# Two-layer encoder on one core: the second block of the embedding gate computed tile by tile

## The chip, the core and the metric

One core of a Trainium2 chip runs the whole program. The metric is the device time of one execution in microseconds (us); several executions are timed and the median counts.

## What is computed

The input is 256 tokens of 1024 features in float32. Two layers run in sequence. Each has a mixer (a gated linear recurrence in layer 0, chunked attention in layer 1), a mixture of 32 experts, and a gated embedding. The change lies in the gated embedding of both layers, and in what comes directly behind it: the norm ahead of the query, key and value projections in layer 0, the final norm in layer 1.

```python
def rmsnorm(x, g):
    y = x * lax.rsqrt(jnp.mean(x * x, axis=-1, keepdims=True) + EPS)
    return y * g

def reference(...):
    for i in range(DEPTH):
        if i == N_A_LAYERS:
            kv = rmsnorm(x, kv_norm) @ w_kv
            ...
        h = rmsnorm(x, norm_mix[i])
        ...
        x = x + mix
        x = x + hier_moe(rmsnorm(x, norm_ffn[i]), ...)
        x = x + (p[i] @ ple_w_proj[i]) * jax.nn.sigmoid(rmsnorm(x, norm_ple[i]) @ ple_w_gate[i])
    return rmsnorm(x, final_norm)
```

## The kernel before

The program is written engine by engine; each engine has its own instruction list in a fixed order, and semaphores tie the lists together. The order of the work is thus the order of the code. The 256 tokens are two **tiles** of 128 (NT = 2). The residual stream lives in `xs` (SBUF) or in `acc` (PSUM, two tiles of 1024). `pb` is four further PSUM banks of 512 columns.

Dense products run as three fp32r products: the weight block of 1024 x 512 and the activations are each split into a high and a low part. ScalarE (ACT) makes the high parts of the weights (`high`, L394), VectorE (DVE) the low parts (`low`, L403), in eight **pieces** per block; the buffers hold eight pieces, so a piece of the next block waits until the same piece of this block is used (`piece_used`, or the end of the block for the eighth). `by_token` (L1352) gives each piece to tile 0 and tile 1 in turn; `by_feature` (L1331) is the form for queries and keys. Weight blocks are called ("b", n): 0 and 1 are the two halves of layer 0's gate, 2 is the first half of the queries, 3 the first half of the keys. Layer 1's gate is ("c", 0) and ("c", 1).

A gated embedding (`embed`) works by column halves j of 512 and tiles t:

- TensorE transposes the stream, then multiplies block 0 into banks 0 and 1 and block 1 into banks 2 and 3 (L1360).
- ACT takes the sigmoid of each bank with the reciprocal root of the norm as scale (L805); DVE multiplies by the projected embedding (L1179) and adds the stream from `acc` (L1180) into `xs`. In layer 1 DVE also multiplies by the final gain into `fin` (L1183).
- For the norm that follows, ACT sums the squares of each half (`half_squares`, L585), DVE makes the mean (L897 for the first halves, L890 for the sum), ACT the root (L627, with a small activation at L575 ahead that brings in the square root's table), DVE the reciprocal (L901). All of them but the squares take both tiles in one instruction.
- Layer 0: DVE writes the scaled stream `hn` (L913), one instruction per tile; TensorE first copies `xs` to `acc` (`inject`, L1278), then transposes `hn` into banks 2 and 3 (`transposes_in_turns`, L1311), of which b = 0 and 1 come ahead of the query product and b = 2 and 3 behind its pieces 0 and 2. Each bank is then split by ACT (`turned_high`, L603) and DVE (`turned_low`, L924), once for the queries and once for keys and values. The first four pieces of ("b", 2) are split by ACT between the sigmoids and the first half's squares (FIRST), the last four behind the root (REST); DVE does REST behind all of `turned_low`.
- Layer 1: DVE scales tile 0 of `fin` (L1266), ACT tile 1 (L880), and SyncE (SP) stores the two tiles (L517).

The experts between the two embeddings stream 32 x 3 blocks of 2 MB each per layer through a ring of eight buffers.

## Time and profile before

| | us |
|---|---|
| median of 3 runs | 1298.13 |
| lowest, highest | 1297.55, 1302.13 |
| the profiled execution, own time | 1297.17 |
| its span in the trace | 1295.4 |
| busy: TensorE, VectorE, ScalarE | 890.0, 376.9, 329.6 |
| mean DMA rate | 353 GB/s |

The profiled execution is one of its own; what it measures on top of the span (1.8 us) lies outside the traced instructions. Its time stands 1.0 us below the median. All positions below are microseconds from the start of the span. Layer 0's embedding ends and the query product starts between 637 and 678; layer 1's embedding and the store are from 1263 to the end.

### The profile page before, as it was taken

Reading aid. Unit: us, or ns where it says so; the run is one execution under the profiler, and the core shown is the slowest. Engines: PE = TensorE matmul, PEld = TensorE weight load, DVE = VectorE, ACT = ScalarE, POOL = GpSimd, SP = SyncE. Lnnn points to the kernel's source line nnn. Section 1 sums busy time; section 2 is a strip of 40 time slices with the busy share of each in tenths; the row PEclk is TensorE's granted clock in tenths of the full one; section 3 lists DMA queues with packets and bytes.
Section 4 is the critical chain, followed back from the end, with each engine's and each line's share of the span. In section 5 each row is a group of like instructions: output and inputs, shape, how many; then the busy total and the mean of one; then the engine's idle time right before and its main releaser. Section 6 shows DMA issues by size and latency. Waiting matters only on the chain.

```text
span 1295.4 us, 20718 instructions
## 1 busy us (share of the span) xinstructions
PE 890.0 (69%) x8789; PEld 605.7 (47%) x8789; DVE 376.9 (29%) x893; ACT 329.6 (25%) x692; POOL 13.3 (1%) x29
## 2 busy tenths in 40 slices
PE   7988986465566566565879779755755656365576
PEld 5977754233334233243669657433423334233345
DVE  5756532010112111111654564310111101110135
ACT  6654341010001001000755654200100110010026
POOL 1000000000000000000000000000000000000000
PEclk9989999797879788798979889997978879887898
DMA  9833689999999999999964335899999999999981
GB/s 352 296 143 130 229 362 428 427 424 429 427 427 424 427 427 427 427 426 403 359 216 163 130 130 208 348 427 427 429 428 429 429 429 429 429 427 427 426 348 49
DMA packets 58187, 457.36 MB, mean 353 GB/s; under 512 B 9321, under 2 KB 11905, under 8 KB 33537
## 3 DMA queue, kind: packets, MB, share of 16 engines
q1 hardware_dynamic: 55344, 453.37, 85.1%
q10 hardware_dynamic: 2768, 2.88, 0.8%
q8 instruction: 61, 1.00, 0.3%
q14 instruction: 14, 0.11, 0.0%
HBM read 455.19 MB, written 1.05 MB: 352 GB/s over the span
## 4 chain that ended last, share of the span: by engine, by line
PE 45%; DMA 41%; DVE 6%; ACT 4%; issue 2%; SPq 0%; DVEq 0%; ACTq 0%
DMA ring<-in_moe_w_up_dram 39%; PE pb L1596 11%; PE pb L1360 8%; PE pb L1340 7%; PE pb L1612 4%; PE pb L1567 4%; PE acc L1379 3%; PE acc L1621 3%; DMA ring<-in_ple_w_gate_dram 2%; DVE work L1142 1%; DVE work L1147 1%; ACT work L773 1%; DVE w_lo L403 1%; DVE hT_lo L924 1%; PE pb L1661 1%
## 5 line engine op out<-in xcount | busy, mean ns | idle before, releaser
L1596 PE MATMUL pb<-ring,work 128*32 128x256 f32 x3968 | 292.4, 459 | 245.5 <-DMA ring<-in_moe_w_up_dram 244.6
L1596 PEld LDWEIGHTS pb<-ring,work 128*32 128x32 f32 x3968 | 160.2, 131 | 371.9 <-issue 328.9
L1612 PE MATMUL pb<-ring,work 128*32 128x256 f32 x2048 | 123.8, 382 | 77.0 <-DVE work L1147 75.6
L1142 DVE TENSOR_TENSOR work<-work,pb 128x128 f32<-128x128 f32 x64 | 23.7, 371 | 514.2 <-ACT work L773 514.2
L773 ACT ACTIVATE work<-pb 128x128 f32<-128x128 f32 x64 | 17.7, 277 | 489.8 <-PE pb L1596 489.8
L403 DVE TENSOR_TENSOR w_lo<-ring,w_hi 128x512 fp32r<-128x512 f32 x176 | 114.8, 691 | 66.7 <-ACT w_hi L394 66.5
L1612 PEld LDWEIGHTS pb<-ring,work 128*32 128x32 f32 x2048 | 64.9, 109 | 135.8 <-DVE work L1147 78.2
L394 ACT ACTIVATE w_hi<-ring 128x512 fp32r<-128x512 f32 x176 | 104.4, 631 | 90.8 <-PE pb L1340 41.1
L778 ACT ACTIVATE work<-pb 32x256 f32<-32x256 f32 x128 | 47.7, 373 | 184.6 <-PE pb L1612 183.1
L1151 DVE COPY work<-pb 32x256 f32<-32x256 f32 x128 | 54.3, 424 | 136.0 <-PE pb L1612 135.2
L1621 PE MATMUL acc<-work 128*128 128x512 f32 x128 | 58.7, 601 | 17.3 <-DVE work L1151 17.3
L1360 PE MATMUL pb<-w_hi,hT_hi 128*128 128x512 f32 x160 | 64.2, 401 | 6.0 <-DVE hT_lo L924 2.8
L1567 PEld LDWEIGHTS pb<-work,hn 128*128 128x128 f32 x512 | 61.0, 196 | 14.9 <-issue 13.4
L1567 PE MATMUL pb<-work,hn 128*128 128x128 f32 x512 | 61.7, 280 | 6.0 <-issue 6.0
L1360 PE MATMUL pb<-w_lo,hT_hi 128*128 128x512 f32 x160 | 63.0, 394 | 0.0
L1360 PE MATMUL pb<-w_hi,hT_lo 128*128 128x512 f32 x160 | 63.0, 393 | 0.0
L1340 PE MATMUL pb<-hT_hi,w_hi 128*128 128x256 f32 x192 | 55.2, 287 | 4.8 <-ACT hn L674 2.9
L1340 PE MATMUL pb<-hT_hi,w_lo 128*128 128x256 f32 x192 | 55.1, 287 | 0.0
L1340 PE MATMUL pb<-hT_lo,w_hi 128*128 128x256 f32 x192 | 55.0, 286 | 0.0
L1137 DVE TENSOR_TENSOR work<-pb,gains 128x512 f32<-128x512 f32 x32 | 22.1, 692 | 89.9 <-PE pb L1567 89.9
L1621 PEld LDWEIGHTS acc<-work 128*128 128x128 f32 x128 | 23.0, 189 | 47.5 <-ACT work L778 24.5
L1340 PEld LDWEIGHTS pb<-hT_hi,w_hi 128*128 128x128 f32 x192 | 37.6, 196 | 5.8 <-ACT hn L674 3.0
(229 smaller groups left out, 916.3 us busy)
## 6 DMA issues: line engine op xcount, KB each, us to landing
ring<-in_moe_w_down_dram SPq DMA_DIRECT2D x64, 2048.0 KB, 28.4
ring<-in_moe_w_gate_dram SPq DMA_DIRECT2D x62, 2048.0 KB, 32.4
ring<-in_moe_w_up_dram SPq DMA_DIRECT2D x62, 2048.0 KB, 34.4
ring<-in_a_w_in_dram SPq DMA_DIRECT2D x7, 2048.0 KB, 16.9
ring<-in_ple_w_gate_dram SPq DMA_DIRECT2D x4, 2048.0 KB, 17.3
ring<-in_w_kv_dram SPq DMA_DIRECT2D x4, 2048.0 KB, 25.8
ring<-in_a_w_o_dram SPq DMA_DIRECT2D x2, 2048.0 KB, 18.8
parked<-in_moe_w_gate_dram SPq DMA_DIRECT2D x2, 2048.0 KB, 13.3
```

The costliest lines, as they stand in the source:

```text
L394: act.activation(w_hi[:, k % SPLIT_BUFS], piece(key, u), ACT.Copy).then_inc(hi_ready, 1)
L403: dve.tensor_tensor(w_lo[:, at], piece(key, u), w_hi[:, at].bitcast(F32), ALU.subtract).then_inc(lo_ready, 1)
L778: act.activation(y_sb[at:at + SLOTS, 256 * g:256 * g + 256], pb[SLOTS * g:SLOTS * g + SLOTS, 3, 0:256], ACT.Copy).then_inc(done[layer], 1)
L1142: dve.tensor_tensor(hid.rearrange("p (c a) -> p a c", c=COLS), silu.rearrange("p (a c) -> p a c", c=COLS), pb[:, 2, P:2 * P].rearrange("p ...
L1151: last = dve.tensor_copy(y_sb[at:at + SLOTS, 256 * g:256 * g + 256], pb[SLOTS * g:SLOTS * g + SLOTS, 3, 0:256])
L1340: last = pe.matmul(pb[:, banks[m // 2], SEQ * (m % 2):SEQ * (m % 2) + SEQ], w[:, P * m:P * m + P], x_t[:, c], start=c == 0 and m % 2 == 0 ...
L1360: last = pe.matmul(pb[:, banks[t], :], x_t[:, c, P * t:P * t + P], w, start=c == 0 and i == 0, stop=c == NC - 1 and i == 2)
L1379: last = pe.matmul(acc[:, t, BANK * m:BANK * m + BANK], x_t[:, c, P * t:P * t + P], w, start=False, stop=True, skip_group_check=True)
L1567: last = pe.matmul(pb[:, j, P * c:P * c + P], hn[:, t, 4 * j + c], pick[:, t].rearrange("p e s -> p (e s)"), start=t == 0, stop=t == NT - 1)
L1596: last = pe.matmul(pb[SLOTS * g:SLOTS * g + SLOTS, 2, 0:256], xg[:, c, at:at + SLOTS], both[:, :, cut:cut + P], start=c == 0, stop=c == NC ...
L1612: last = pe.matmul(pb[SLOTS * g:SLOTS * g + SLOTS, 3, 0:256], hidT[:, SLOTS * c:SLOTS * c + SLOTS], ring[:, s_down, cut:cut + 256], start= ...
L1621: last = pe.matmul(acc[:, t, BANK * j:BANK * j + BANK], pick_gT[:, P * t:P * t + P], y_sb[:, BANK * j:BANK * j + BANK], start=False, stop= ...
```

## The change

In both embeddings, block 1 of the gate goes through tile 0 completely, then through tile 1 (`by_tile`), so that bank 2 is complete halfway through the block. Mean, root and reciprocal are made per tile. ACT loads the square root's table for tile 0, then the sigmoid's again (a small activation at L821) for tile 1's sigmoid, then the square root's again. In layer 0 the copy to `acc` and the transposes of b = 0 and 1 go by tiles, tile 1's scaled stream is written in two halves, the remaining transposes come behind pieces 0 and 1, and the splits of ("b", 2) are cut into 3 and 5 pieces on ACT and 2 and 6 on DVE. In layer 1 tile 0 is scaled and stored as soon as its norm is known, and tile 1 is scaled half by ACT and half by DVE. Nothing that is computed changes.

```diff
             for t in range(NT):
-                sp.wait_ge((fin_0, fin_1)[t], 1)
+                sp.wait_ge((fin_0, fin_1)[t], t + 1)
                 sp.dma_start(out[0].rearrange("(t p) d -> p t d", p=P)[:, t], fin[:, t]).then_inc(out_done, 16)
...
                 high(act, (phase, 1), range(PIECES))
-                for j in range(2):
-                    for t in range(NT):
-                        n = 4 * layer + 2 * j + t
-                        act.wait_ge(gate_ps, n + 1)
-                        if j:
-                            act.wait_ge(xs_ready, n - 1)
-                        act.wait_ge(rstd_ready, 3 + 3 * layer)
-                        act.activation(sig[:, t], pb[:, 2 * j + t, :], ACT.Sigmoid,
-                                       scale=rstd[:, t:t + 1]).then_inc(sig_ready, 1)
-                    if j == 0:
-                        if layer == 0:
-                            high(act, ("b", 2), FIRST)
-                        for t in range(NT):
-                            act.wait_ge(xs_ready, 4 * layer + t + 1)
-                            half_squares(0, t)
-                sqrt_table(3 + 3 * layer, root)
+                stage = 3 + 3 * layer
+
+                def gate(j, t):
+                    n = 4 * layer + 2 * j + t
+                    act.wait_ge(gate_ps, n + 1)
+                    if j:
+                        act.wait_ge(xs_ready, n - 1)
+                    act.wait_ge(rstd_ready, stage)
+                    act.activation(sig[:, t], pb[:, 2 * j + t, :], ACT.Sigmoid,
+                                   scale=rstd[:, t:t + 1]).then_inc(sig_ready, 1)
+
                 for t in range(NT):
-                    act.wait_ge(xs_ready, 4 * layer + 3 + t)
-                    half_squares(1, t)
-                roots(3 + 3 * layer)
+                    gate(0, t)
+                for t in range(NT):
+                    act.wait_ge(xs_ready, 4 * layer + t + 1)
+                    half_squares(0, t)
+                gate(1, 0)
+                sqrt_table(7 + 2 * layer, ones)
+                act.wait_ge(xs_ready, 4 * layer + 3)
+                half_squares(1, 0)
+                act.wait_ge(ms_tile0, layer + 1)
+                act.activation(root[:, 0:1], ms[:, 0:1], ACT.Sqrt).then_inc(root_tile0, 1)
+                act.activation(spare[:, 8 + 2 * layer:9 + 2 * layer], ones[:, 0:1], ACT.Sigmoid)
                 if layer == 0:
-                    high(act, ("b", 2), REST)
+                    high(act, ("b", 2), (0, 1, 2))
+                gate(1, 1)
+                sqrt_table(stage, ones)
+                act.wait_ge(xs_ready, 4 * layer + 4)
+                half_squares(1, 1)
+                act.wait_ge(ms_ready, stage + 1)
+                act.activation(root[:, 1:2], ms[:, 1:2], ACT.Sqrt).then_inc(root_ready, 1)
+                if layer == 0:
+                    high(act, ("b", 2), range(3, PIECES))
             moe(0)
...
             act.wait_ge(rstd_ready, 7)
-            act.wait_ge(pre_ready, 4)
-            act.activation(fin[:, 1], fin[:, 1], ACT.Copy, scale=rstd[:, 1:2]).then_inc(fin_1, 1)
+            act.wait_ge(pre_ready, 2)
+            act.activation(fin[:, 1, 0:BANK], fin[:, 1, 0:BANK], ACT.Copy, scale=rstd[:, 1:2]).then_inc(fin_1, 1)
         @block.vector
...
                 low(dve, ("bc"[layer], 1))
-                for j in range(2):
+                stage = 3 + 3 * layer
+
+                def gated(j, t):
+                    n = 4 * layer + 2 * j + t
                     half = slice(BANK * j, BANK * j + BANK)
-                    if j:
-                        if layer == 0:
-                            low(dve, ("b", 2), FIRST)
-                        mean_square_half(3 + 3 * layer)
-                    for t in range(NT):
-                        n = 4 * layer + 2 * j + t
-                        dve.wait_ge(sig_ready, n + 1)
-                        step.link(dve.tensor_tensor(sig[:, t], sig[:, t], xs[:, t, half], ALU.mult))
-                        dve.tensor_tensor(xs[:, t, half], sig[:, t], acc[:, t, half], ALU.add).then_inc(xs_ready, 1)
-                    for t in range(NT if layer else 0):
-                        dve.wait_ge(xs_ready, 4 * layer + 2 * j + t + 1)
+                    dve.wait_ge(sig_ready, n + 1)
+                    step.link(dve.tensor_tensor(sig[:, t], sig[:, t], xs[:, t, half], ALU.mult))
+                    dve.tensor_tensor(xs[:, t, half], sig[:, t], acc[:, t, half], ALU.add).then_inc(xs_ready, 1)
+                    if layer:
+                        dve.wait_ge(xs_ready, n + 1)
                         dve.tensor_tensor(fin[:, t, half], xs[:, t, half], fin_gain[:, half],
                                           ALU.mult).then_inc(pre_ready, 1)
+                def mean_square_tile(t, done):
+                    dve.wait_ge(sq_done, squares_until(stage) - NT + t + 1)
+                    col = slice(t, t + 1)
+                    dve.scalar_tensor_tensor(out=ms[:, col], in0=ssq[:, col], scalar=1.0 / D, in1=ms_0[:, col],
+                                             op0=ALU.mult, op1=ALU.add).then_inc(done, 1)
+
+                def scaled(t, chunks):
+                    return dve.tensor_scalar(hn[:, t, chunks], xs[:, t].rearrange("p (q c) -> p c q", c=NC)[:, chunks],
+                                             rstd[:, t:t + 1], None, ALU.mult)
+
+                gated(0, 0)
+                gated(0, 1)
+                mean_square_half(stage)
+                gated(1, 0)
+                mean_square_tile(0, ms_tile0)
+                dve.wait_ge(root_tile0, layer + 1)
+                step.link(dve.reciprocal(rstd[:, 0:1], root[:, 0:1]))
+                if layer == 0:
+                    scaled(0, slice(0, NC)).then_inc(hn_ready, 1)
+                    low(dve, ("b", 2), (0, 1))
+                else:
+                    dve.wait_ge(pre_ready, 3)
+                    dve.tensor_scalar(fin[:, 0], fin[:, 0], rstd[:, 0:1], None, ALU.mult).then_inc(fin_0, 1)
+                gated(1, 1)
+                mean_square_tile(1, ms_ready)
+                dve.wait_ge(root_ready, stage + 1)
+                dve.reciprocal(rstd[:, 1:2], root[:, 1:2]).then_inc(rstd_ready, 1)
+                dve.wait_ge(rstd_ready, stage + 1)
+                if layer == 0:
+                    scaled(1, slice(0, NC // 2)).then_inc(hn_first, 1)
+                    scaled(1, slice(NC // 2, NC)).then_inc(hn_ready, 1)
+                else:
+                    dve.wait_ge(pre_ready, 4)
+                    dve.tensor_scalar(fin[:, 1, BANK:], fin[:, 1, BANK:], rstd[:, 1:2], None,
+                                      ALU.mult).then_inc(fin_1, 1)
+
             moe(0)
             embed(0)
-            norm(3, xs)
             dve.wait_ge(injected, 2)
             turned_low(3)
-            low(dve, ("b", 2), REST)
+            low(dve, ("b", 2), range(2, PIECES))
             for j in range(3, 8):
...
             embed(1)
-            mean_square(6)
-            inverse_root(6)
-            dve.wait_ge(pre_ready, 4)
-            dve.tensor_scalar(fin[:, 0], fin[:, 0], rstd[:, 0:1], None, ALU.mult).then_inc(fin_0, 1)
         @block.tensor
...
                     last.then_inc(tr_ps, 1)
-            def transposes_in_turns(b):
-
-                if b == 0:
+            def transposes_in_turns(b, tiles=range(NT)):
+
+                if b >= 2:
                     pe.wait_ge(hn_ready, 2 * 3 + 2)
-                elif b >= 2:
                     pe.wait_ge(ht_ready, split_at(3, 2 * b - 3))
                 for c in (2 * b, 2 * b + 1):
-                    for t in range(NT):
+                    for t in tiles:
                         at = SEQ * (c % 2) + P * t
                         last = pe.transpose(pb[:, 2 + b % 2, at:at + P], hn[:, t, c], ident[:])
-                last.then_inc(tr_ps, 1)
+                if NT - 1 in tiles:
+                    last.then_inc(tr_ps, 1)
             def split_weight(key, u):
...
                 yield last
+
+            def by_tile(key, n, banks):
+
+                for t in range(NT):
+                    for c in range(NC):
+                        for i, (w, x_t) in enumerate(parts(key, c, n)):
+                            last = pe.matmul(pb[:, banks[t], :], x_t[:, c, P * t:P * t + P], w,
+                                             start=c == 0 and i == 0, stop=c == NC - 1 and i == 2)
+                        if t == NT - 1 and c < NC - 1:
+                            last.then_inc(piece_used, 1)
+                    yield last
             def add_mixed(phase, j, h, pieces=range(PIECES)):
...
                 transposes_by_feature(stage)
-                for j in range(2):
-                    for last in by_token(("bc"[layer], j), 1 + 3 * layer, (2 * j, 2 * j + 1), free_none):
-                        last.then_inc(gate_ps, 1)
+                for last in by_token(("bc"[layer], 0), 1 + 3 * layer, (0, 1), free_none):
+                    last.then_inc(gate_ps, 1)
+                for last in by_tile(("bc"[layer], 1), 1 + 3 * layer, (2, 3)):
+                    last.then_inc(gate_ps, 1)
             moe(0)
             embed(0)
-            inject(first=1).then_inc(injected, 1)
-            transposes_in_turns(0)
-            transposes_in_turns(1)
+            inject(tiles=(0,), first=1)
+            pe.wait_ge(hn_ready, 2 * 3 + 1)
+            for b in range(2):
+                pe.wait_ge(sig_ready, 3 + b)
+                transposes_in_turns(b, (0,))
+            inject(tiles=(1,), first=1).then_inc(injected, 1)
+            pe.wait_ge(hn_first, 1)
+            for b in range(2):
+                transposes_in_turns(b, (1,))
             def project_qkv(n, free, behind=None):
...
                 p_v(end - 2)
-            project_qkv(0, free_none, lambda c: transposes_in_turns({0: 2, 2: 3}[c]) if c in (0, 2) else None)
+            project_qkv(0, free_none, lambda c: transposes_in_turns(2 + c) if c < 2 else None)
             project_qkv(1, free_none)
...
```

ACT in layer 0's embedding, from the first sigmoid of block 1 on (`work<-pb,rstd` is a sigmoid, `w_hi<-ring` the high part of a piece, `hn,ssq<-xs` the squares). Before:

```order
L805 ACTIVATE work<-pb,rstd 128x512 [waits rstd_ready,xs_ready,gate_ps] x2
L575 ACT_TABLE_LOAD
L575 ACTIVATE spare<-root 128x1
L585 ACTIVATE hn,ssq<-xs 128x512 [waits xs_ready] x2
L627 ACTIVATE root<-ms 128x2 [waits ms_ready]
L394 ACTIVATE w_hi<-ring 128x512 [waits piece_used,landed2]
L394 ACTIVATE w_hi<-ring 128x512 [waits piece_used] x2
L394 ACTIVATE w_hi<-ring 128x512 [waits gate_ps]
L603 ACTIVATE qT_hi<-pb,gains 128x256 [waits tr_ps,injected]
```

And with the change:

```order
L807 ACTIVATE work<-pb,rstd 128x512 [waits rstd_ready,xs_ready,gate_ps]
L576 ACT_TABLE_LOAD
L576 ACTIVATE spare<-ones 128x1
L586 ACTIVATE hn,ssq<-xs 128x512 [waits xs_ready]
L820 ACTIVATE root<-ms 128x1 [waits ms_tile0]
L821 ACT_TABLE_LOAD
L821 ACTIVATE spare<-ones 128x1
L395 ACTIVATE w_hi<-ring 128x512 [waits piece_used,landed2]
L395 ACTIVATE w_hi<-ring 128x512 [waits piece_used] x2
L807 ACTIVATE work<-pb,rstd 128x512 [waits rstd_ready,xs_ready,gate_ps]
L576 ACT_TABLE_LOAD
L576 ACTIVATE spare<-ones 128x1
```

Before, one table load stands between both sigmoids and the root. Now tile 1's sigmoid stands behind tile 0's root, a load (L821) and three pieces, and its root behind one more load (the second L576). The list goes on with the squares of tile 1, the root, five pieces (four before) and the first split of the turned stream (L604, L603 before).

DVE in the same place, from the mean of the first halves to the low parts of the turned stream. Before:

```order
L897 TENSOR_SCALAR ms<-ssq 128x2 [waits sq_done]
L1179 TENSOR_TENSOR work<-work,xs 128x512 [waits sig_ready,dve_step]
L1180 TENSOR_TENSOR xs<-work,acc 128x512 [waits dve_step]
L1179 TENSOR_TENSOR work<-work,xs 128x512 [waits sig_ready]
L1180 TENSOR_TENSOR xs<-work,acc 128x512 [waits dve_step]
L890 SCALAR_TENSOR_TENSOR ms<-ssq,ms 128x2 [waits sq_done]
L901 RECIPROCAL rstd<-root 128x2 [waits root_ready]
L913 TENSOR_SCALAR hn<-xs,rstd 128x1024 [waits rstd_ready]
L913 TENSOR_SCALAR hn<-xs,rstd 128x1024
L924 SCALAR_TENSOR_TENSOR qT_lo<-pb,gains,qT_hi 128x256 [waits hT_hi_ready,injected]
```

And with the change:

```order
L1198 SCALAR_TENSOR_TENSOR ms<-ssq,ms 128x1 [waits sq_done]
L1211 RECIPROCAL rstd<-root 128x1 [waits root_tile0]
L1202 TENSOR_SCALAR hn<-xs,rstd 128x1024 [waits dve_step]
L404 TENSOR_TENSOR w_lo<-ring,w_hi 128x512 [waits hi_ready] x2
L1188 TENSOR_TENSOR work<-work,xs 128x512 [waits sig_ready]
L1189 TENSOR_TENSOR xs<-work,acc 128x512 [waits dve_step]
L1198 SCALAR_TENSOR_TENSOR ms<-ssq,ms 128x1 [waits sq_done]
L1221 RECIPROCAL rstd<-root 128x1 [waits root_ready]
L1202 TENSOR_SCALAR hn<-xs,rstd 128x512 [waits rstd_ready]
L1202 TENSOR_SCALAR hn<-xs,rstd 128x512
L936 SCALAR_TENSOR_TENSOR qT_lo<-pb,gains,qT_hi 128x256 [waits hT_hi_ready,injected]
```

Tile 0's scaled stream (L1202) and two pieces now stand ahead of tile 1's product and sum; the other six pieces of ("b", 2) stand behind `turned_low`, where four stood.

TensorE, from the copy to `acc` to the query product. Before:

```order
L1278 MATMUL acc<-xs,ident 128x512 [waits xs_ready] x4
L1311 MATMUL pb<-ident,hn 128x128 [waits hn_ready]
L1311 MATMUL pb<-ident,hn 128x128 x7
L1340 MATMUL pb<-qT_hi,w_hi 128x256 [waits lo_ready,ht_ready]
L1340 MATMUL pb<-qT_lo,w_hi 128x256
```

And with the change:

```order
L1318 MATMUL acc<-xs,ident 128x512 [waits xs_ready] x2
L1350 MATMUL pb<-ident,hn 128x128 [waits sig_ready,hn_ready]
L1350 MATMUL pb<-ident,hn 128x128
L1350 MATMUL pb<-ident,hn 128x128 [waits sig_ready]
L1350 MATMUL pb<-ident,hn 128x128
L1318 MATMUL acc<-xs,ident 128x512 [waits xs_ready] x2
L1350 MATMUL pb<-ident,hn 128x128 [waits hn_first]
L1350 MATMUL pb<-ident,hn 128x128 x3
L1380 MATMUL pb<-qT_hi,w_hi 128x256 [waits lo_ready,ht_ready]
L1380 MATMUL pb<-qT_lo,w_hi 128x256
```

Tile 1's two transposes per bank now stand in a group of their own behind its copy, and each bank is complete only with them.

## Rows read from the trace of the kernel before

**Rows 1.** The page's chain that ended last, by engine:

```profile
PE 45%; DMA 41%; DVE 6%; ACT 4%; issue 2%; SPq 0%; DVEq 0%; ACTq 0%
```

**Rows 2.** The chain of waits: start us, us, what it ran through:

```profile
626.19 21.41 PE pb L1360 x93
...
670.39 30.34 PE pb L1340 x240
...
781.22 16.56 PE acc L1379 x72
...
1263.51 21.47 PE pb L1360 x93
```

**Rows 3.** Timeline of ACT, layer 0: start, us, what [idle before <-releaser]:

```profile
640.50 1.27 ACT L805 ACTIVATE work<-pb,rstd 128x512 f32<-128x512 f32 x2
...
647.62 1.37 ACT L805 ACTIVATE work<-pb,rstd 128x512 f32<-128x512 f32 x2 [2.55 <-PE pb L1360]
649.00 1.28 ACT L575 ACT_TABLE_LOAD   x1
...
650.40 0.61 ACT L585 ACTIVATE hn<-xs 128x512 f32<-128x512 f32 x1
...
651.18 0.63 ACT L585 ACTIVATE hn<-xs 128x512 f32<-128x512 f32 x1
...
652.24 2.17 ACT L394 ACTIVATE w_hi<-ring 128x512 fp32r<-128x512 f32 x4
656.04 0.84 ACT L603 ACTIVATE qT_hi<-pb,gains 128x256 fp32r<-128x256 f32 x2 [1.63 <-PE pb L1311]
```

**Rows 4.** Timeline of DVE, layer 0:

```profile
651.94 0.16 DVE L890 SCALAR_TENSOR_TENSOR ms<-ssq,ms 128x2 f32<-128x2 f32 x1 [0.79 <-ACT hn L585]
...
652.57 2.20 DVE L913 TENSOR_SCALAR hn<-xs,rstd 128x1024 f32<-128x1024 f32 x2
657.71 0.88 DVE L924 SCALAR_TENSOR_TENSOR qT_lo<-pb,gains,qT_hi 128x256 fp32r<-128x256 f32 x2 [2.94 <-ACT hT_hi L603]
...
667.99 0.88 DVE L924 SCALAR_TENSOR_TENSOR qT_lo<-pb,gains,qT_hi 128x256 fp32r<-128x256 f32 x2 [2.65 <-ACT hT_hi L603]
...
669.56 5.50 DVE L403 TENSOR_TENSOR w_lo<-ring,w_hi 128x512 fp32r<-128x512 f32 x9
```

**Rows 5.** Timeline of TensorE, layer 0:

```profile
654.83 1.97 PE L1311 MATMUL pb<-ident,hn 128*128 128x128 f32 x8 [2.50 <-DVE hn L913]
...
665.75 0.60 PE L1311 MATMUL pb<-ident,hn 128*128 128x128 f32 x4
...
670.39 0.36 PE L1340 MATMUL pb<-qT_hi,w_hi 128*128 128x256 f32 x1 [2.63 <-DVE w_lo L403]
...
677.67 0.28 PE L1340 MATMUL pb<-qT_hi,w_hi 128*128 128x256 f32 x1
```

**Rows 6.** Windows: from:to, us, PE busy (count), granted clock, DMA share, GB/s:

```profile
658.00:664.20 6.20, 5.95 (x28) 0.50 0.74 275
...
671.00:674.40 3.40, 3.40 (x18) 0.51 0.28 69
674.40:700.00 25.60, 25.60 (x217) 1.00 0.54 197
```

**Rows 7.** Timeline of ACT, layer 1:

```profile
1276.67 1.27 ACT L805 ACTIVATE work<-pb,rstd 128x512 f32<-128x512 f32 x2
...
1290.28 1.15 ACT L880 ACTIVATE work<-work,rstd 128x1024 f32<-128x1024 f32 x1 [0.23 <-DVE rstd L901]
```

**Rows 8.** Timeline of DVE, layer 1:

```profile
1273.66 4.91 DVE L403 TENSOR_TENSOR w_lo<-ring,w_hi 128x512 fp32r<-128x512 f32 x8 [3.40 <-ACT w_hi L394]
1278.48 0.69 DVE L1179 TENSOR_TENSOR work<-work,xs 128x512 f32<-128x512 f32 x1
```

**Rows 9.** The two stores: SP's timeline, and the line's time to landing:

```profile
1291.06 0.84 SPq L517 DMA_DIRECT2D out_dram<-work  x2
...
DMA to landing us min/median/max: 2.7/3.1/3.6
```

3 lines of the change are left out of this document (2 added, 1 removed).

## The prediction

> **What bounds the kernel now.** I read the chain of waits first. By engine it is shared between TensorE (45%) and DMA (41%) [rows 1]: the expert stages wait for 2 MB blocks, the dense stages are TensorE's. Four pieces of it matter here [rows 2]: both gate blocks of layer 0 as one unbroken run of TensorE (from 626.19, 21.41 us, so 93 recorded matmuls at 0.23), the query product and what follows from 670.39, the attention's output product that ends at 797.78, with the expert stream of layer 1 behind it, and the run of both gate blocks of layer 1 from 1263.51. Nothing in between is slack: the stream's last free buffers are given by that output product. What layer 0's embedding loses or gains is therefore handed on to the end in full.
>
> Then the timelines of the two places. In layer 0, between the end of the gate (648.1) and the query product in full flow (670.39), TensorE mostly waits: for the norm, for the split of the transposed banks, and at last 2.63 us for a low weight piece [rows 5], because DVE makes pieces 4 to 7 only behind the last bank's split (667.99, then 669.56) [rows 4]. In layer 1 the chain is sigmoid, product and sum, squares, root, scale, store.
>
> **The unit prices**, all from rows. Two sigmoids take 1.27, one 0.69 at most. A table load with the small activation behind it takes from 649.00 to 650.40, 1.4 to 1.5 us [rows 3]. Product, sum and the multiplication by the final gain have one shape and take 0.69 each [rows 8]. From the start of a half's squares to the mean is 0.76 (651.18 to 651.94), from the mean to the first scaled write 0.63 (651.94 to 652.57), root and reciprocal included. A scaled tile is 1.1 (2.20 for two), half a tile some 0.57. High pieces run at 0.51 each with 0.63 for the last (2.17 for four) [rows 3, 4]. Low pieces come every 0.6.
>
> **TensorE's block by tiles.** The matmul count is the same, so the block ends where it did, at 648.1. A tile alone uses a piece every 0.68 instead of 1.37 us. DVE delivers one every 0.6. In layer 1 the low pieces run from 1273.66, eight in 4.91 [rows 8], so the first is there at 1274.35; TensorE's run of both blocks starts at 1263.51 [rows 2], 48 matmuls at 0.23 to a block, so block 1 begins at about 1274.5. The margin is only 0.2 us at the first piece and grows after it. Cost nothing; if the final gain's load, for which DVE waits there, came later, block 1 would wait in either order.
>
> **Layer 0, to the split of the first bank.** Bank 2 is complete at 642.7, half a block (24 x 0.23) before the end. But ACT's list has the squares of block 0 ahead of its sigmoid: the block's sigmoids are at 640.50 [rows 3], DVE's two products and sums follow until 644.0, so ACT is held until 644.8. Sigmoid of tile 0 to 645.5; its product and sum run beside the table load, both to 647.0; squares and mean 647.8; tile 0's root ends 648.2. So far 4 us are won for tile 0 (652.3 before). Now ACT does what was not there: the load back to the sigmoid (to 649.7) and three pieces (to 651.4). Tile 1's sigmoid, ready since 648.1 and before made by 649.0, ends at 652.1. Another load, beside product and sum, to 653.5; squares, mean at 654.4, first scaled write 655.0. That was 652.57: tile 1 is 2.4 us late. The half tile write (0.57 instead of 2.20) gives 1.6 back, so the transposes start at 655.6 instead of 654.83 [rows 5], and four of them rather than eight are left. Behind its root (654.8) ACT still has five pieces, until 657.5. The first split of a turned bank, at 656.04 before [rows 3], goes to 657.5: **1.5 us later**, and DVE's (657.71) and TensorE's first query matmul with it.
>
> **Layer 0, the query product.** Before, the transposes of the last two banks came behind pieces 0 and 2, now behind 0 and 1. In the slow state of the clock, in which this stretch ran before (granted 0.50 from 658.00 to 664.20, the 1.2 GHz level [rows 6]), a piece is 12 matmuls of 256 columns at 1.2 GHz, 12 x 0.213 = 2.56 us. From 659.7: piece 0 to 662.3, four transposes (half of the eight's 1.97 at most [rows 5]) to 663.1, piece 1 to 665.7, and there the last transposes, where they stood before (665.75). The last bank is thus split when it was, and DVE turns to its low pieces at about 669.5 as before. The 1.5 us are won back, since one piece less stands ahead of the last transposes. But TensorE has done two pieces by then, not four. At 670.4 it starts piece 2, where it started piece 4. The wait of 2.63 us is not removed but lengthened to about 4, and **two pieces, 24 matmuls, lie behind it instead of ahead**. Before, the 48 matmuls from 670.39 took until 677.67 [rows 5], 18 of them at the slow clock [rows 6]. At full clock 217 records fill 25.6 us, 0.118 each [rows 6]. Now 72: about 19 slow to 674.4, then 53 x 0.118 = 6.3, so until 680.7. **+3.0 us**. At full clock the extra 24 are 2.8, at the slow one 5.1; I take 3.1, near the low end, since before the clock was back within 4 us. The blocks behind run at TensorE's pace, with high and low pieces ready well ahead (DVE 5.50 for nine [rows 4]); the loads that wait for a low piece of ("b", 2) start 1 us later, for a block needed 70 us on. Covered.
>
> **Layer 1, the tail.** Sigmoids of block 0 end at 1277.94 [rows 7], DVE is free at 1278.5 [rows 8]. Product, sum and gain now go tile by tile (the 0.69 of the gain slips ahead of tile 1): tile 1's sum is done at 1281.94, its squares at 1282.7. Sigmoid of bank 2 to 1283.35; load to 1284.85; squares, mean 1285.7, root 1286.1. Load to 1287.6; tile 1's sigmoid to 1288.3; load to 1289.75 beside product and sum; squares, mean 1290.6; scale starts 1291.2 instead of 1290.28 and takes half of 1.15, some 0.65: the last store can go at 1291.9. Before, both were issued from 1291.06 in 0.84, so the second at 1291.5, and their 1 MB shared the DMA engines; they took 2.7 to 3.6 to land [rows 9]. Now tile 0 is issued at 1287.3 and only 0.5 MB is left: at the page's mean rate of 353 GB/s 1.5 us less transfer, of which I take 1.0, as the last transfer runs alone. 0.4 later, 1.0 sooner: **-0.6 us**, with bounds of -1.1 (the whole transfer won) and +0.4 (nothing won).
>
> **Sum.** +3.1 - 0.6 = +2.5 us. Against the profiled execution, 1297.17, that is 1299.7; the median of the runs lies 1.0 higher, so I name 1300.6. The steps' own bounds (2.4 to 5.4 in layer 0, -1.1 to +0.4 in layer 1) give 1299.4 to 1303.9. A measurement of this kernel can tell a change from none at about 0.5%, 6.5 us.
>
> **What a table switch costs.** The load is 1.28 us, the sigmoids ahead of it end at 648.99 (647.62 + 1.37), and it starts at 649.00 [rows 3]: no wait between them. The Trainium skill, "ScalarE: Activation LUTs", section "What ACT_TABLE_LOAD costs", adds a drain of 1.38 us to each switch, 2.66 us in all, which speaks against this change with its two further switches per embedding; by it the sum would be some 5.5 us higher. The rows don't bear it out.
>
> **Rivals.**
> - *The clock stays slow.* If TensorE, after the longer wait, stayed at the 1.2 GHz level for the whole query block, 72 x 0.213 = 15.3 us from 670.4 end at 685.7, 8.0 later: with the tail +7.4, 1305.5. It decides above 0.5% only if practically the whole block is slow. For it: 658.00 to 664.20 was slow for over 6 us of work. Against it: the clock came back in both places [rows 6]. Chance 0.04.
> - *The switches cost more.* Each of the two added switches per embedding lies on the path of tile 1. If each held ACT for another load's length, 1.28, while activations are still in its pipe, that is 5.1 on top of 2.5: 1305.7. The rows at 649.00 speak against it. Chance 0.03. The drain of the Trainium skill, above, would be this case.
> - *The clock is quick.* If pieces 0 and 1 ran at 0.118, the last transposes would come 2 us sooner and piece 2 at 668.3; 72 x 0.118 = 8.5 from there ends at 676.8, 0.9 sooner than before: -1.5 with the tail, 1296.6, or 0 if part of it is slow; 1297.5 in the middle. For it: TensorE has work scattered over 648 to 656. Against: it idles 3 us ahead of the product. Chance 0.08.
> - *The loss is absorbed* by the expert stage's waits for DMA: -0.6, 1297.5. Against it stands the output product in the chain [rows 2]. Chance 0.05.
> - *Tile 0 hides completely:* its root, its switches and the three pieces done by 648.1, so that tile 1's sigmoid starts there. The first split then comes 3 us earlier than above, which pays for the two pieces (layer 0: 0), and the tail is 2 us shorter: -2.6, 1295.5. Against it: the first switch alone ends at 647.0, and ACT has 4.4 us of work behind it. Chance 0.03.
>
> The forecast itself has 0.75, and 0.02 remain for something unseen. Faster by over 0.5%, with half of the unseen and a little of the forecast's spread: 0.02. Slower, the first two rivals and the same: 0.08. Within: 0.90. The range takes in the quick cases' 1297.0 and the forecast's upper bound, 1304.2.
>
> **What would show it.** Right: in layer 0 tile 1's sigmoid near 651.4, the first split near 657.5, a wait of about 4 us for a low piece ahead of the third query piece, which starts near 670.4; four more table loads; in layer 1 tile 0's store near 1287 and the last near 1292. Wrong: no such wait, the third piece before 669, or the first expert blocks of layer 1 not moved by about 3 us.

## The result, and the profile after

The changed kernel takes 1300.6 us in the median (1298.01 to 1305.58), the kernel before 1298.24 in the same comparison. The ratio is 1.0021, with a 95% interval of 1.0011 to 1.0030: 2.7 us slower, between 1.4 and 3.9. That is below the 0.5% at which I set the bound of "no change", and still clear of zero over 22 executions of each. The profiled execution has 1299.12 us and a span of 1297.4.

One profiled execution against another does not give this number. The end of the gate's matmuls in layer 0, whose two blocks take 21.91 us in either kernel, lies at 648.10 in the trace before and at 646.23 in the one after, and anywhere up to 650.87 in those of the experiments. From the end of the query block to layer 1's first sigmoids the 14 traces have 598.9 to 603.4 us. So I read positions from two marks: in layer 0 from the **gate's end** (the last gate matmul's start plus its 0.23), in layer 1 from the start of block 0's two sigmoids. The query block's end is the start of the next block's first matmul.

The timeline of TensorE after the change, layer 0 (start us, us, what, x count, [idle before <-releaser]; L1318 is `inject`, L1350 the transposes, L1380 the query product, L1415 the gate's block 1):

```profile
646.00 0.39 PE L1415 MATMUL pb<-w_lo,hT_hi 128*128 128x512 f32 x1
...
647.95 0.38 PE L1350 MATMUL pb<-ident,hn 128*128 128x128 f32 x2
649.87 0.44 PE L1350 MATMUL pb<-ident,hn 128*128 128x128 f32 x2 [1.54 <-ACT work L807]
650.14 3.14 PE L1318 MATMUL acc<-xs,ident 128*128 128x512 f32 x4
653.42 1.11 PE L1350 MATMUL pb<-ident,hn 128*128 128x128 f32 x4
657.14 0.39 PE L1380 MATMUL pb<-qT_hi,w_hi 128*128 128x256 f32 x1 [2.61 <-DVE qT_lo L936]
...
662.07 0.60 PE L1350 MATMUL pb<-ident,hn 128*128 128x128 f32 x4
666.72 0.55 PE L1380 MATMUL pb<-qT_hi,w_hi 128*128 128x256 f32 x1 [4.04 <-DVE w_lo L404]
...
677.71 0.28 PE L1380 MATMUL pb<-qT_hi,w_hi 128*128 128x256 f32 x1
```

The row at 666.72 is the one that the prediction asked for. TensorE has done two pieces of the query block, not four, and waits 4.04 us for the low part of the third (2.63 for the fifth before [rows 5]). The second transposes wait for ACT's sigmoid of tile 1, 1.54 us. ACT in the same place (L807 sigmoid, L576 and L821 switches, L395 high pieces, L604 the split):

```profile
643.47 1.28 ACT L576 ACT_TABLE_LOAD   x1
...
645.96 0.20 ACT L820 ACTIVATE root<-ms 128x1 f32<-128x1 f32 x1 [0.23 <-DVE ms L1198]
646.18 1.28 ACT L821 ACT_TABLE_LOAD   x1
647.48 0.20 ACT L821 ACTIVATE spare<-ones 128x1 f32<-128x1 f32 x1
647.59 1.65 ACT L395 ACTIVATE w_hi<-ring 128x512 fp32r<-128x512 f32 x3
649.14 0.67 ACT L807 ACTIVATE work<-pb,rstd 128x512 f32<-128x512 f32 x1
649.83 1.28 ACT L576 ACT_TABLE_LOAD   x1
...
652.35 2.69 ACT L395 ACTIVATE w_hi<-ring 128x512 fp32r<-128x512 f32 x5
654.95 0.82 ACT L604 ACTIVATE qT_hi<-pb,gains 128x256 fp32r<-128x256 f32 x2
```

In these rows ACT waits only 0.23 us ahead of the root, but it does work that tile 1 has to stand behind: tile 1's sigmoid comes 2.9 us behind the gate's end (the second before started by 0.2), the first split 8.72 behind it (7.94 before, [rows 3]). DVE holds the low pieces behind the last split, as before [rows 4], only now six of the query block's are in the row:

```profile
664.31 0.88 DVE L936 SCALAR_TENSOR_TENSOR qT_lo<-pb,gains,qT_hi 128x256 fp32r<-128x256 f32 x2 [1.01 <-ACT hT_hi L604]
...
665.89 5.50 DVE L404 TENSOR_TENSOR w_lo<-ring,w_hi 128x512 fp32r<-128x512 f32 x9
```

Windows of TensorE, layer 0 (from:to, us, busy (count), granted clock, DMA share, GB/s), cut at the end of piece 0's fast matmuls, at the end of the wait, at the clock's return and at the end of the query block:

```profile
657.00:658.20 1.20, 1.06 (x9) 1.00 1.06 389
658.20:661.60 3.40, 3.40 (x19) 0.51 0.64 243
...
666.70:671.80 5.10, 5.08 (x24) 0.50 0.20 43
671.80:677.70 5.90, 5.90 (x50) 0.99 0.81 321
```

The clock stood at 2.4 GHz for the first matmuls and at 1.2 GHz for 24 of them behind the long wait. The query block ends at 677.71, 31.48 us behind the gate's end, where it was 29.57 (677.67 - 648.10). How much of this is handed on shows at the end of the attention's output product:

```profile
780.95 16.56 PE acc L1430 x72
```

It ends at 797.51, 151.3 us behind the gate's end, and 149.7 before (797.78, [rows 2]): 1.6 us later.

Layer 1, ACT's timeline:

```profile
1279.33 1.27 ACT L807 ACTIVATE work<-pb,rstd 128x512 f32<-128x512 f32 x2
...
1285.28 0.67 ACT L807 ACTIVATE work<-pb,rstd 128x512 f32<-128x512 f32 x1
...
1288.46 0.20 ACT L820 ACTIVATE root<-ms 128x1 f32<-128x1 f32 x1 [0.23 <-DVE ms L1198]
...
1290.08 0.67 ACT L807 ACTIVATE work<-pb,rstd 128x512 f32<-128x512 f32 x1
...
1293.62 0.72 ACT L892 ACTIVATE work<-work,rstd 128x512 f32<-128x512 f32 x1 [0.23 <-DVE rstd L1221]
```

SP's timeline (the store of tile 1 is in the same group) and the landing of the stores:

```profile
1289.67 5.04 SPq L518 DMA_DIRECT2D out_dram<-work  x2
...
DMA to landing us min/median/max: 2.6/2.6/2.6
```

Tile 0 is stored at 1289.67, 10.3 us behind the first sigmoids. That is early and worth less than it seems, since tile 1's norm ends later than both tiles' did: its scale starts 14.3 us behind the sigmoids, 13.6 before [rows 7]. The last store then runs alone and lands in 2.6 us, not up to 3.6 [rows 9]. The span ends 18.07 us behind the sigmoids, 18.73 before: 0.66 sooner.

### The profile page after: what moved, and what is told of

It is laid out like the page before. It is cut to its first block, busy times and chain, and to the rows that moved or that the text cites. A ratio compares the mean times of both kernels' runs of the same rounds, so it can differ in the third digit from the quotient of the medians.

```text
span 1297.4 us, 20754 instructions
## 1 busy us (share of the span) xinstructions
PE 893.8 (69%) x8789; PEld 607.3 (47%) x8789; DVE 379.2 (29%) x899; ACT 336.4 (26%) x702; POOL 13.1 (1%) x29
## 4 chain that ended last, share of the span: by engine, by line
PE 43%; DMA 41%; DVE 6%; ACT 6%; issue 3%; SPq 0%; ACTq 0%; DVEq 0%
DMA ring<-in_moe_w_up_dram 38%; PE pb L1647 11%; PE pb L1380 8%; PE pb L1618 4%; PE pb L1400 4%; PE pb L1663 4%; PE acc L1430 3%; PE acc L1672 3%; DMA ring<-in_ple_w_gate_dram 2%; ACT w_hi L395 2%; PE pb L1574 1%; DVE w_lo L404 1%; DVE work L1154 1%; DVE work L1159 1%; ACT hT_hi L604 1%
## 5 line engine op out<-in xcount | busy, mean ns | idle before, releaser
L774 ACT ACTIVATE work<-pb 128x128 f32<-128x128 f32 x64 | 17.8, 278 | 483.1 <-PE pb L1647 483.1
L395 ACT ACTIVATE w_hi<-ring 128x512 fp32r<-128x512 f32 x176 | 104.7, 631 | 92.6 <-PE pb L1380 44.4
L1618 PEld LDWEIGHTS pb<-work,hn 128*128 128x128 f32 x512 | 64.1, 205 | 19.3 <-issue 18.4
L1618 PE MATMUL pb<-work,hn 128*128 128x128 f32 x512 | 64.9, 289 | 10.2 <-issue 10.2
L1380 PE MATMUL pb<-hT_hi,w_hi 128*128 128x256 f32 x192 | 55.1, 287 | 4.4 <-ACT hn L675 2.9
L1400 PE MATMUL pb<-w_hi,hT_hi 128*128 128x512 f32 x128 | 51.0, 398 | 6.0 <-DVE hT_lo L936 2.8
L1380 PE MATMUL pb<-hT_lo,w_hi 128*128 128x256 f32 x192 | 54.9, 286 | 0.0
L1380 PE MATMUL pb<-hT_hi,w_lo 128*128 128x256 f32 x192 | 54.9, 286 | 0.0
L1400 PE MATMUL pb<-w_lo,hT_hi 128*128 128x512 f32 x128 | 50.0, 390 | 0.0
L1400 PE MATMUL pb<-w_hi,hT_lo 128*128 128x512 f32 x128 | 49.9, 390 | 0.0
L1380 PEld LDWEIGHTS pb<-hT_hi,w_hi 128*128 128x128 f32 x192 | 37.4, 195 | 5.4 <-ACT hn L675 3.0
```

The source lines that it names most:

```text
L395: act.activation(w_hi[:, k % SPLIT_BUFS], piece(key, u), ACT.Copy).then_inc(hi_ready, 1)
L1380: last = pe.matmul(pb[:, banks[m // 2], SEQ * (m % 2):SEQ * (m % 2) + SEQ], w[:, P * m:P * m + P], x_t[:, c], start=c == 0 and m % 2 == 0 ...
L1400: last = pe.matmul(pb[:, banks[t], :], x_t[:, c, P * t:P * t + P], w, start=c == 0 and i == 0, stop=c == NC - 1 and i == 2)
L1618: last = pe.matmul(pb[:, j, P * c:P * c + P], hn[:, t, 4 * j + c], pick[:, t].rearrange("p e s -> p (e s)"), start=t == 0, stop=t == NT - 1)
```

## The experiments

Times are medians, each with the ratio to the kernel before on the same chip and its interval. Positions in layer 0 are from the gate's end, in layer 1 from the first sigmoids ("end" is the span's end).

| kernel | first split | last transposes | wait for a low piece | query block ends | layer 1: end | time, ratio |
|---|---|---|---|---|---|---|
| before | 7.94 | 17.65 | 2.63 | 29.57 | 18.73 | 1298.24 |
| changed | 8.72 | 15.84 | 4.04 | 31.48 | 18.07 | 1300.6, 1.0021 |
| 1 layer 1 only | 7.49 | 17.15 | 2.64 | 29.08 | 16.98 | 1298.01, 1.0007 (0.9992 to 1.0021) |
| 2 layer 0 only | 9.00 | 16.14 | 4.04 | 31.76 | 18.78 | 1300.49, 1.0016 (1.0007 to 1.0026) |
| 3 four pieces ahead | 9.02 | 16.58 | 1.20 | 27.04 | 17.87 | 1295.64, 0.9984 (0.9973 to 0.9995) |
| 4 one switch | 7.66 | 15.90 | 1.17 | 26.37 | 17.70 | 1296.02, 0.9976 (0.9961 to 0.9991) |
| 5 before, low pieces first | 7.49 | 15.75 | none | 23.30 | 18.86 | 1294.36, 0.9968 (0.9956 to 0.9981) |
| 6 changed, low pieces first | 8.69 | 17.92 | none | 26.99 | 18.08 | 1296.65, 0.9985 (0.9967 to 1.0002) |
| 7 one switch, low pieces first | 6.54 | 14.38 | none | 23.43 | 17.80 | 1292.47, 0.9954 (0.9936 to 0.9972) |
| 8 an extra pair of switches | 8.65 | 15.78 | 4.04 | 30.58 | 21.15 | 1303.71, one execution |
| 9 changed, fillers | 8.68 | 14.27 | 4.04 | 29.08 | 18.03 | 1299.55, 1.0014 (0.9999 to 1.0029) |
| 10 as 7, fillers | 6.54 | 12.38 | none | 21.43 | 17.80 | 1292.87, 0.9963 (0.9951 to 0.9975) |
| 11 as 5, layer 1 as 7 | 7.48 | 16.85 | none | 24.46 | 17.67 | 1292.79, 0.9962 (0.9949 to 0.9975) |
| 12 two pieces alone | 7.48 | 15.47 | 4.04 | 31.02 | 18.70 | 1300.91, 1.0030 (1.0019 to 1.0042) |

Where layer 0 is the same, the query block's end differs between traces: 29.57 and 29.08 for the form before, 30.58 to 31.76 for the changed one, 23.30 and 24.46 for 5 and 11. It is TensorE's clock that differs (mean granted clock over the query block 0.89 in 5 and 0.82 in 11). A difference of up to 1.2 us between two traces means nothing by itself.

**1 and 2: one layer alone.** Each has the change in one layer and the form before in the other (the listings of the change, chosen by layer).

> Only layer 1 has the change; layer 0 is as before. Theory A (the changed kernel's trace, read from block 0's sigmoids: last store issued 15.0 us behind them, 14.8 before, and the span ends 18.1 behind them, 18.7 before): the tail gains 0.6 us and no more, so the time is 0.6 below the kernel before, and in the trace the span ends 18.0 to 18.2 us behind the start of block 0's sigmoids. Rival B (the whole loss sits in the tail, in the two added table loads on tile 1's path): 2.5 us above the kernel before, and the span ends 20 or more behind them.

> Only layer 0 has the change; layer 1 is as before. Theory A: the loss sits here. From the end of the gate's matmuls to the end of the query block 31.5 us (31.48 in the changed kernel, 29.57 before), so 1.9 to 3.1 us above the kernel before. Rival B (loss in the tail): no more than 0.5 above it, and 29.6 us for that stretch.

Layer 0 alone has the loss, 1300.49 and 31.76. Layer 1 alone can't be told from the kernel before in time. Its end came at 16.98, not at 18.0 to 18.2, because the mark itself stands late in this one trace: the gate's block 0 began at half clock (granted 0.50 from 1263.00 to 1266.00, 1.00 at the block's start in the two others), so the sigmoids come 15.25 us behind the gate's first matmul, and 13.16 in the kernel before and in the changed one. The 16.98 is therefore no gain over 18.07. DVE's low pieces start with the final gain's load, which came early against that late mark, so the first halves' mean stands at 4.98, in the changed kernel at 6.08. From that mean to the end it is 12.00, in the changed kernel 11.99 (18.07 - 6.08), and 13.06 before. Rival B is out by these positions; the time alone, 1.0 us below to 2.7 above the kernel before, would not exclude its 2.5.

**3: four pieces ahead.**

```diff
-                    high(act, ("b", 2), (0, 1, 2))
+                    high(act, ("b", 2), (0, 1, 2, 3))
...
-                    low(dve, ("b", 2), (0, 1))
+                    low(dve, ("b", 2), (0, 1, 2, 3))
...
-            low(dve, ("b", 2), range(2, PIECES))
+            low(dve, ("b", 2), range(4, PIECES))
```

> The changed kernel with four instead of two low pieces of the first query block made ahead of the split of the turned stream (and four high ones ahead of tile 1's sigmoid, four behind the root). Theory A (the loss is the two pieces, 24 matmuls, that lie behind the wait for a low piece): the transposes of the last banks stay where they are, TensorE does pieces 2 and 3 inside the wait, and the query block ends 2 to 5 us earlier, 26.5 to 29.5 us behind the gate's end; the time is 2 to 5 below the changed kernel. Rival C (the loss comes from the later first split, that is from the table switches on ACT): the query block ends within 0.5 of the changed kernel's 31.48.

The first split is not earlier (9.02), the last transposes not either (16.58), all switches stand, and the query block ends 4.4 us sooner; the time is 4.8 us below the changed kernel's by the ratios and now below the kernel before. TensorE's row at the wait, which now stands at piece 4:

```profile
667.57 0.36 PE L1380 MATMUL pb<-qT_hi,w_hi 128*128 128x256 f32 x1 [1.20 <-DVE w_lo L404]
```

**12: the two pieces alone.** The reverse test, on the kernel before.

```diff
-                            low(dve, ("b", 2), FIRST)
+                            low(dve, ("b", 2), (0, 1))
...
-            low(dve, ("b", 2), REST)
+            low(dve, ("b", 2), range(2, PIECES))
...
-            project_qkv(0, free_none, lambda c: transposes_in_turns({0: 2, 2: 3}[c]) if c in (0, 2) else None)
+            project_qkv(0, free_none, lambda c: transposes_in_turns(2 + c) if c < 2 else None)
```

> The kernel before with nothing by tiles and no added switch, but with two instead of four low pieces ahead of the split, six behind it, and the transposes behind pieces 0 and 1. Theory A (the step that the prediction named): first split at 7.5 to 8 as before, last transposes at 14.5 to 15.5 instead of 17.65, wait for a low piece of about 4 us, query block ended at 30 to 31.5 instead of 29.57, so 0.5 to 2 above the kernel before. Rival C (the loss needs the added switches): within 0.3 us of 29.57 or below.

No tile order, no added switch, and the wait and the query block's end of the changed kernel:

```profile
669.67 0.55 PE L1340 MATMUL pb<-qT_hi,w_hi 128*128 128x256 f32 x1 [4.04 <-DVE w_lo L403]
```

The position is as expected. The time, 3.9 us above the kernel before by the ratio (2.5 to 5.4), is more than the 1.5 to 1.9 us of the position and more than the 0.5 to 2 I had expected.

**5 and 6: the low pieces ahead of the split.** One line changes its place in the kernel before (5), and likewise in the changed one (6, with `range(2, PIECES)`).

```diff
             dve.wait_ge(injected, 2)
+            low(dve, ("b", 2), REST)
             turned_low(3)
-            low(dve, ("b", 2), REST)
```

> The kernel before with one line moved: DVE makes the last four low pieces of the first query block ahead of the split of the turned stream, in the 2.94 us in which it waited for ACT's first split, not behind it. Theory A (the order of the low pieces against the split is what makes TensorE wait at piece 4, and four of them, 2.5 us, fit into that wait): no wait for a low piece, first split unchanged at 7.5 to 8 us behind the gate's end, query block ended at 25 to 26.5 instead of 29.6; 3 to 4.5 us below the kernel before. Rival E (the wait is only handed on to the last bank's split, which piece 6 needs): ended at 27.5 or later, 0 to 2 below.

> The changed kernel with the same line moved: all six remaining low pieces ahead of the split. Theory A: the query block ends 25 to 26.5 us behind the gate's end instead of 31.5, though DVE starts its split 0.5 to 1 us later; 5 to 6.5 us below the changed kernel. Rival C (the later first split and the switches make the loss): within 1 us of the changed kernel.

DVE's timeline in 5: the four pieces fit where it had waited 2.94 us for ACT [rows 4], and the split starts no later.

```profile
653.11 2.20 DVE L913 TENSOR_SCALAR hn<-xs,rstd 128x1024 f32<-128x1024 f32 x2
655.23 2.49 DVE L403 TENSOR_TENSOR w_lo<-ring,w_hi 128x512 fp32r<-128x512 f32 x4
657.73 0.88 DVE L924 SCALAR_TENSOR_TENSOR qT_lo<-pb,gains,qT_hi 128x256 fp32r<-128x256 f32 x2
```

The wait for a low piece is gone and the block ends 6.3 us sooner (5.1 in 11, which has the same layer 0), more than the 4 I had reckoned. Here the granted clock is 1.00 from 663.64 to the block's end, where before it stood at 0.51 behind the wait [rows 6]. The time is 4.2 us below the kernel before (2.5 to 5.7), within what I expected. In 6 the six pieces take 3.69 us; they hold DVE's split, the first query matmul comes at 11.78 instead of 10.91, and the block ends at 26.99, half a microsecond past what I expected. The time is 4.7 us below the changed kernel's by the ratios, known to some 2.6 us, so the 5 to 6.5 that I expected are not excluded.

**4 and 7: one switch.** Tile 1's sigmoid goes ahead of the only load of the square root's table; the root is again for both tiles. In layer 0 two pieces stand between tile 0's sigmoid and its squares in 7, four behind the squares in 4. In 7 DVE also makes four further low pieces ahead of the split and two behind it, and in layer 1 tile 1 is scaled half by ACT and half by DVE. ACT's part of the edit, as 7 has it:

```diff
                 gate(1, 0)
-                sqrt_table(7 + 2 * layer, ones)
+                if layer == 0:
+                    high(act, ("b", 2), (0, 1))
                 act.wait_ge(xs_ready, 4 * layer + 3)
                 half_squares(1, 0)
-                act.wait_ge(ms_tile0, layer + 1)
-                act.activation(root[:, 0:1], ms[:, 0:1], ACT.Sqrt).then_inc(root_tile0, 1)
-                act.activation(spare[:, 8 + 2 * layer:9 + 2 * layer], ones[:, 0:1], ACT.Sigmoid)
-                if layer == 0:
-                    high(act, ("b", 2), (0, 1, 2))
                 gate(1, 1)
                 sqrt_table(stage, ones)
                 act.wait_ge(xs_ready, 4 * layer + 4)
                 half_squares(1, 1)
-                act.wait_ge(ms_ready, stage + 1)
-                act.activation(root[:, 1:2], ms[:, 1:2], ACT.Sqrt).then_inc(root_ready, 1)
+                roots(stage)
```

> Block 1 of the gate by tiles as in the changed kernel, but tile 1's sigmoid comes ahead of the one load of the square root's table, and the root is taken for both tiles at once, in both layers; four pieces ahead. The tail's stores are as before. Theory A (each added switch delays tile 1 by its 1.28 us load and its small activation, and the rest of tile 0's early work is worth the 1.3 us that DVE no longer spends on it behind the block's end): in layer 0 the first split comes at 6.0 to 6.5 us behind the gate's end (7.94 before, 8.72 in the changed kernel), the query block ends at 23.5 to 27; in layer 1 the mean comes 1.0 us sooner than before, 12.0 instead of 13.0 us behind block 0's sigmoids; in all 4 to 7 us below the kernel before. Rival D (the clock of TensorE takes what is won, since the idle stretches only move): 0 to 2 us below the kernel before.

> The one-switch kernel with two high pieces instead of four ahead of tile 1's sigmoid (four held it by 1.3 us), four low pieces ahead of the split and two behind it, and the tail's tile 1 scaled half by ACT and half by DVE with separate stores. Theory A: tile 1's sigmoid at 0.2 us behind the gate's end, first split at 6.3 to 7.0, query block ended at 22.5 to 25; span end 17.0 us behind block 0's sigmoids in layer 1 (18.7 before). 6 to 8 us below the kernel before, so below both. Rival D (TensorE's slow clock behind the idle stretch eats it): 3 to 5 below.

In 4 the first split missed its range: 7.66, since ACT's four pieces ran past the gate's end and tile 1's sigmoid started at 1.49, not at 0.2. With two ahead (7) it starts at 0.19 and the split at 6.54. In layer 1 the mean comes 12.0 and 12.1 us behind the sigmoids (12.98 before, 13.66 changed). The span of 7 ends at 17.80, not at the 17.0 that I expected: from the mean to the end it takes 5.7 us, and 5.75 in the kernel before (18.73 - 12.98), so scaling tile 1 in halves won nothing. Both kernels are below both others. 4 is 3.1 us below the kernel before (1.2 to 5.1), under the 4 to 7 expected; 7, at 0.9954, is 6.0 below (3.6 to 8.3), the lowest ratio here, though 10 and 11 can't be told from it.

**8: the price of a switch.**

```diff
+                if layer:
+                    act.activation(spare[:, 11:12], ones[:, 0:1], ACT.Sqrt)
+                    act.activation(spare[:, 12:13], ones[:, 0:1], ACT.Sigmoid)
                 if layer == 0:
                     high(act, ("b", 2), (0, 1, 2))
```

> The changed kernel with one further pair of switches in layer 1, between tile 0's root and tile 1's sigmoid: one small square root and one small sigmoid on a spare column, each with its table load. It prices a switch. Theory A (a switch is its load and the small activation, 1.28 + 0.20, with nothing drained): tile 1's sigmoid and the last store 2.9 to 3.0 us later than in the changed kernel, last mean 16.6 us behind block 0's sigmoids instead of 13.66. Rival F (each switch also drains for about another load): 5.5 us later or more.

```profile
1290.05 0.20 ACT L820 ACTIVATE root<-ms 128x1 f32<-128x1 f32 x1 [0.23 <-DVE ms L1201]
1290.27 1.28 ACT L821 ACT_TABLE_LOAD   x1
1291.57 0.20 ACT L821 ACTIVATE spare<-ones 128x1 f32<-128x1 f32 x1
1291.78 1.28 ACT L823 ACT_TABLE_LOAD   x1
1293.07 0.20 ACT L823 ACTIVATE spare<-ones 128x1 f32<-128x1 f32 x1
1293.28 1.28 ACT L824 ACT_TABLE_LOAD   x1
1294.57 0.20 ACT L824 ACTIVATE spare<-ones 128x1 f32<-128x1 f32 x1
1294.68 0.67 ACT L807 ACTIVATE work<-pb,rstd 128x512 f32<-128x512 f32 x1
```

A switch is 1.5 us from load to load, with its small activation; the last mean stands at 16.73 instead of 13.66, 3.07 for two switches. Each load starts 0.02 us behind the activation ahead of it. The Trainium skill, "ScalarE: Activation LUTs", section "What ACT_TABLE_LOAD costs", has 1283 ns of load plus 1380 ns of drain, 2.66 us for every switch to a different set; an estimate for two is 5.3 us. The trace agrees with the load (1283 ns) and not with the drain.

**9 and 10: TensorE's clock.** Two matmuls fill the idle stretch ahead of the query product (the banks are overwritten by it).

```diff
                 transposes_in_turns(b, (1,))
+            for n in range(2):
+                pe.matmul(pb[:, n, :], ident[:], hn[:, n, 0:4].rearrange("p c q -> p (c q)"), start=True, stop=True)
```

> The changed kernel with two more matmuls (tile t's first 512 columns of the scaled stream against the identity, into banks 0 and 1, which the query product then overwrites) in the 2.6 us in which TensorE waits ahead of the query product. It asks what TensorE's clock costs there. In the changed kernel pieces 0 and 1 and their transposes take from 10.91 to about 16.4 us behind the gate's end, the later part of it at half clock, and the six pieces behind the wait 11.0 us. Theory A (the idle stretch lets the clock fall): piece 1 runs at full clock, the last transposes come 1 to 1.5 us earlier (14.4 to 14.9), and the query block ends 30 to 30.6 instead of 31.5, since the second idle stretch is untouched. Rival G (the clock falls anyway): no difference over 0.3 us, or later by the fillers' own time.

> The same two matmuls in the kernel with one switch and the low pieces first, which has only one idle stretch ahead of the query product (2.76 us) and then no wait. It ends the query block 23.43 us behind the gate's end. Theory A: all of it at full clock, 8 pieces of 1.43 and twice 0.6 for transposes from 9.0, so ended at 21.6 to 22.3, 1 to 2 us less time. Rival G: 23.4 or more.

The windows of 7, from the gate's end to the first query matmul and from there to the block's end:

```profile
648.86:657.84 8.98, 4.86 (x17) 0.87 1.09 322
657.84:672.29 14.45, 14.45 (x105) 0.85 0.53 184
```

and of 10:

```profile
650.87:659.85 8.98, 6.59 (x21) 1.00 1.09 324
659.85:672.30 12.45, 12.45 (x105) 1.00 0.65 222
```

The query block of 7 and that of 10 have the same 105 matmuls with nothing between them; at full clock they take 12.45 us, otherwise 14.45. In 9 the last transposes come at 14.27 and the block ends at 29.08, even 1 us below what I expected. These are one trace each, but the 2.0 and the 1.5 to 2.7 us that the fillers win lie above the 1.2 of scatter. The time does not follow: 10 is not below 7 (1292.87 against 1292.47, the intervals overlap).

**11: is work by tiles worth anything in layer 0?** The line of 5 in layer 0, the form of 7 in layer 1.

> The one-line move of the low pieces in layer 0 (nothing by tiles there), and the one-switch form by tiles in layer 1 alone. Theory A (in layer 0 the work by tiles wins nothing once the low pieces come first: both forms ended the query block at 23.3 and 23.4 us): the time of the one-switch kernel, 4.5 to 6.5 us below the kernel before, query block ended at 23.3, span end 17.8 us behind block 0's sigmoids. Rival H (work by tiles in layer 0 is worth the 1 us by which its first split came earlier): 1 us or more above the one-switch kernel in both the block's end and the time.

1292.79 against 1292.47: no difference that can be measured. The query block ends at 24.46, 1 us behind 7's, while 5, whose layer 0 is the same, was at 23.30. Rival H can't be held up against that scatter, nor wholly excluded.

## Why the prediction came out

The size and the sign were right: +2.5 us forecast, +2.7 measured (1.4 to 3.9). The mechanism that carries the loss was right too. But the steps behind it were not all right, by positions they come to half the forecast, and that the two figures stand so close is in part luck.

- *The block by tiles costs nothing.* It holds: 21.91 us from its first matmul to its end before (626.19 to 648.10), 21.91 after (624.32 to 646.23).
- *The first split 1.5 us later.* The mechanism holds, the term was too large: 0.78 between these two traces, 1.2 between the means of all (8.8 where the change stands in layer 0, 7.6 for the form before). ACT's steps came 0.4 to 0.7 us sooner than I had added up; tile 1's sigmoid stood at 2.9 from the gate's end, I had 3.3.
- *The last bank split when it was.* This step failed. The last transposes came at 15.84, not at 17.6. Of the 1.8 us, 0.7 are the query product's earlier start (10.91, I had 11.6) and 0.8 are piece 0, which took 1.80 us (657.14 to 658.94) and not 2.56, because its first nine matmuls ran at full clock where I had put the whole of pieces 0 and 1 at half. That was the rival of the quick clock, true for a part of one piece. In 3 and 6 piece 0 took 2.72 us, so this part is not the change's in every trace. With one piece less ahead of them the transposes came at 15.8 to 16.1 in the traces of the changed layer 0 (14.3 with fillers), 17.2 and 17.7 for the form before.
- *Two pieces behind the wait, 3.0 us.* The step that carries the loss. Wait 4.04 (about 4 forecast). Four pieces ahead remove 4.4 us (3), and two pieces alone, without tiles or switches, make the loss (12). Its size was low by 0.7: the six pieces took 10.99 us, not 10.3, with 24 matmuls at half clock instead of 19.
- *Layer 0 in sum.* +1.9 us by the positions, not +3.1: the two errors above, -1.8 at the transposes, +0.7 in the block. The prediction's sign of being wrong, the third piece before 669, thus came about: from the gate's end it is 20.9, and the piece started at 20.49. (The working gives +3.0, of which the sum makes 3.1; and the upper bound is 1303.9 in one place and 1304.2 in another.)
- *The tail, -0.6.* It holds: -0.66, from a scale 0.7 later (0.9 forecast) and a last transfer that runs alone, 2.6 us and not 3.6.
- *A switch costs its load and its small activation, and nothing is drained.* It holds in 8, 1.5 us for each.
- *Handed on in full.* From the query block's end to the end of the attention's output product it is 119.8 to 120.6 us in all 14 traces, so up to there it holds, and the change moved that end by 1.6 us, not by 3. Behind it, to layer 1's first sigmoids, the traces have 478.7 to 483.1, with no order by what layer 0 did: the scatter of 4.5 us between the traces lies in this stretch, which holds layer 1's experts.

By positions the sum is then +1.9 - 0.66 = +1.3 us, and the interval of the time starts at 1.4. The 12th kernel has the same gap, +1.5 to +1.9 by position and +2.5 to +5.4 by time, and so has the 10th (-8.1 and -0.9 by position, -3.2 to -6.4 by time). In 11 of the 12 kernels that have a ratio the time lies above the sum of the positions, by 1.1 to 4.3 us; only in 2 do the two agree, to 0.2. The positions are held against one trace of the kernel before, whose stretch through layer 1's experts, 478.9, is the second shortest of the 14. Whether the gap comes from this one trace, or that stretch takes back a part of what layer 0 wins and adds to what it loses, stays open.

Where the change's own gain went: tile 0's sigmoid, product, sum and squares did move under tile 1's matmuls, and that is worth 1.0 us of norm in layer 1 where nothing else is added (4, 7). The changed kernel gives it back, as tile 0's early root and store need two further switches of 1.5 us, and tile 1, which ends the stage, stands behind both. The early store wins most of that again (from the last mean to the end 4.4 us, and 5.7 in 4 and 7), so the changed span ends at 18.07 and those two at 17.70 and 17.80.

## What to carry to other kernels

In this kernel, splitting a stage by tiles paid for what the last tile was spared. Work that makes the first tile finish early and stands ahead of the last tile on the same engine has to win more than it costs the last one. In layer 1 it put the last mean 1.6 us later than the form with one switch has it, and the early store won 1.3 of that. Before a stage is reordered, look at the wait that ends last in it: here it was a low weight piece that stood behind a split in DVE's list while DVE had idled for 2.9 us ahead of that split, and moving one line was worth more than all the tile work. Where an idle stretch moves or grows, count the matmuls that then lie behind it, at the half clock.
